# Low halves of the feed-forward weights: subtracted by GpSimd instead of VectorE

## The edit

In both feed-forward stages the subtraction that makes the low half of a G, U or D tile moves from VectorE's program to GpSimd's, with the same operands, semaphores and order of tiles. The first two tiles stand ahead of GpSimd's part of the normalization. GpSimd gets the loop over the chunks, which it did not have.

```diff
--- before.py
+++ after.py
@@ -2125,7 +2125,29 @@
 
         @block.gpsimd
         def _(pool):
+            def low(kind, x):
+                pool.wait_ge(rounded[kind], x + 1)
+                pool.tensor_tensor(wl[kind][:, :], raw[kind], wh[kind][:, :].bitcast(F32), ALU.subtract
+                                   ).then_inc(split[kind], 1)
+
+            def chunk(c, par):
+                final = at(c, CHUNKS - 1)
+                if not at(c, 0):
+                    low("D", 2 * c - 2)
+                low("G", 2 * c + 1)
+                low("U", 2 * c + 1)
+                if not at(c, 0):
+                    low("D", 2 * c - 1)
+                if not final:
+                    low("G", 2 * c + 2)
+                    low("U", 2 * c + 2)
+
+            low("G", 0)
+            low("U", 0)
             n_gpsimd(pool)
+            chunks(pool.Fori, chunk)
+            for half in range(2):
+                low("D", 2 * CHUNKS - 2 + half)
 
         @block.scalar
         def _(act):
@@ -2171,11 +2193,6 @@
 
         @block.vector
         def _(dve):
-            def low(kind, x):
-                dve.wait_ge(rounded[kind], x + 1)
-                dve.tensor_tensor(wl[kind][:, :], raw[kind], wh[kind][:, :].bitcast(F32), ALU.subtract
-                                  ).then_inc(split[kind], 1)
-
             def join(f, first=False):
                 dve.wait_ge(silu, f + 1)
                 dve.wait_ge(made["U"], f + 1)
@@ -2198,32 +2215,19 @@
                                       ).then_inc(added, 1)
 
             def chunk(c, par):
-                final = at(c, CHUNKS - 1)
-                if not at(c, 0):
-                    low("D", 2 * c - 2)
-                low("G", 2 * c + 1)
                 join(2 * c, first=at(c, 0))
-                low("U", 2 * c + 1)
                 hid(par, 0, 2 * c)
                 if not at(c, 0):
                     add(c, 0)
-                    low("D", 2 * c - 1)
-                if not final:
-                    low("G", 2 * c + 2)
                 join(2 * c + 1)
-                if not final:
-                    low("U", 2 * c + 2)
                 hid(par, 1, 2 * c + 1)
                 if not at(c, 0):
                     add(c, 1)
 
             n_vector[0](dve)
-            low("G", 0)
-            low("U", 0)
             n_vector[1](dve)
             chunks(dve.Fori, chunk)
             for half in range(2):
-                low("D", 2 * CHUNKS - 2 + half)
                 add(CHUNKS, half)
```

## The program it belongs to

```python
def swiglu(h, wg, wu, wd):
    return (jax.nn.silu(h @ wg) * (h @ wu)) @ wd

# each layer, D_MODEL = 1024, FF_DIM = 2816:
xp = xp + swiglu(rmsnorm(xp, norm_ffn[l]), w_gate[l], w_up[l], w_down[l])
xs = xs + swiglu(rmsnorm(xs, norm_ffn[l]), w_gate[l], w_up[l], w_down[l])
```

## The kernel as it stood

| what | value |
|---|---|
| time, median of 3 runs | 3105.15 us (3103.75 to 3107.74) |
| span of the profiled execution (its own time is not given apart) | 3099.2 us |
| TensorE matmul busy | 2877.3 us (93%) |
| VectorE busy | 1391.5 us (45%) |
| ScalarE busy | 726.7 us (23%) |
| GpSimd busy | 388.4 us (13%) |
| DMA | 185.06 MB, mean 60 GB/s |

### One profiled run, no edit

One profiled execution on the slowest core, in us unless ns is written; L12 is line 12 of the kernel. 1 busy time (PEld: TensorE's weight loads), 2 busy tenths in 40 slices (PEclk: granted clock), 3 DMA queues, 4 the chain that ended last, 5 costly groups with the idle time before them and its releaser, 6 DMA issues. The chain is left out here.

```text
span 3099.2 us, 39288 instructions
## 1 busy us (share of the span) xinstructions
PE 2877.3 (93%) x16603; PEld 2642.1 (85%) x16603; DVE 1391.5 (45%) x1900; ACT 726.7 (23%) x1368; POOL 388.4 (13%) x351
## 2 busy tenths in 40 slices
PE   7989999898799999999999799677889999999998
PEld 6867777674498999999999799455889999999997
DVE  4589887781223233222332544366342233223334
ACT  4433333542113111111111322221321111111110
POOL 3266124123201000000000100051010000000000
PEclk8999999999899999999999899866889999999999
DMA  5033452123402111211111111000111111211111
GB/s 176 13 105 102 134 158 92 58 98 89 137 21 69 41 41 42 62 41 42 41 44 32 39 42 37 22 14 27 58 40 49 41 42 41 61 41 41 41 48 63
DMA packets 224027, 185.06 MB, mean 60 GB/s; under 512 B 22811, under 2 KB 184879, under 8 KB 223721
## 3 DMA queue, kind: packets, MB, share of 16 engines
q1 hardware_dynamic: 216273, 160.29, 17.5%
q0 software_dynamic: 7584, 22.30, 2.3%
HBM read 151.00 MB, written 31.40 MB: 59 GB/s over the span
## 5 line engine op out<-in xcount | busy, mean ns | idle before, releaser
L2197 DVE TENSOR_TENSOR xt<-ps,xt 128x1056 f32<-128x1056 f32 x176 | 221.0, 1256 | 204.1 <-PE ps L1981 204.1
L1981 PE MATMUL ps<-ffn_high,f_whG 128*128 128x352 f32 x1056 | 230.0, 326 | 12.4 <-DVE ffn_low L1911 8.5
L1981 PE MATMUL ps<-f_hidh,f_whD 128*128 128x352 f32 x1056 | 228.6, 325 | 9.9 <-DVE f_wlD L2176 9.9
L1981 PE MATMUL ps<-ffn_low,f_whG 128*128 128x352 f32 x1056 | 229.2, 325 | 0.0
L1981 PE MATMUL ps<-f_hidh,f_wlD 128*128 128x352 f32 x1056 | 228.8, 324 | 0.0
L1981 PE MATMUL ps<-ffn_low,f_whU 128*128 128x352 f32 x1056 | 228.7, 324 | 0.0
L1981 PE MATMUL ps<-f_hidl,f_whD 128*128 128x352 f32 x1056 | 227.9, 324 | 0.0
L1981 PE MATMUL ps<-ffn_high,f_whU 128*128 128x352 f32 x1056 | 227.8, 324 | 0.0
L1981 PE MATMUL ps<-ffn_high,f_wlG 128*128 128x352 f32 x1056 | 227.4, 324 | 0.0
L1981 PE MATMUL ps<-ffn_high,f_wlU 128*128 128x352 f32 x1056 | 226.6, 323 | 0.0
L1106 PE MATMUL ps<-pe_wh,even_high 128*128 128x512 f32 (+1 forms) x504 | 204.8, 406 | 12.0 <-POOL pe_wl L807 12.0
(11 more groups left out here) (492 smaller groups left out, 4767.0 us busy)
## 6 DMA issues: line engine op xcount, KB each, us to landing
pe_raw<-in_w_in_even_dram SPq DMA_DIRECT2D x56, 256.0 KB, 3.3
ht_even<-in_w_gate_dram SPq DMA_DIRECT2D x22, 512.0 KB, 5.1
ht_even<-in_w_up_dram SPq DMA_DIRECT2D x22, 512.0 KB, 6.3
ht_even<-in_w_down_dram SPq DMA_DIRECT2D x22, 512.0 KB, 4.0
ht_odd<-in_w_gate_dram SPq DMA_DIRECT2D x22, 512.0 KB, 5.1
ht_odd<-in_w_up_dram SPq DMA_DIRECT2D x22, 512.0 KB, 5.9
ht_odd<-in_w_down_dram SPq DMA_DIRECT2D x22, 512.0 KB, 3.9
op_w<-in_w_in_odd_dram SPq DMA_DIRECT2D x16, 512.0 KB, 4.0
```

Source lines behind the costliest of these rows:

```text
L1981: last = pe.matmul(g.ps[0:out_rows, b0 + c, 0:THIRD], lhs, rhs[:, c * THIRD:(c + 1) * THIRD], start=(first and n == 0), stop=(final and n ...
L2197: dve.tensor_tensor(xv, g.ps[:, 3 * (m % 2):3 * (m % 2) + 3, 0:THIRD], xv, ALU.add).then_inc(added, 1)
```

## Expected

The prediction took TensorE to set the time in the feed-forward stages. To 3105.15 us it added 4 x 1.2 = 4.8 us for four longer tail pauses, giving 3110 us, with a range of 3105 to 3117.

## Timing with the edit

New time over old: 1.0084, so slower.

The changed kernel took 3131.93 us (median of 4 runs, 3128.02 to 3133.2) against 3104.45 us (4 runs, 3103.18 to 3107.74). The ratio is 1.0084, with a 95% interval of 1.0069 to 1.0098: slower by 21 to 30 us, where 5 us had been forecast.

What follows compares the result with a forecast made beforehand.

Steps and rivals of the forecast that it cites:

- That GpSimd and VectorE do not disturb each other: Subtractions side by side: no contention expected, as two VectorE operations took 2.53 us beside GpSimd's and 2.54 us without it.
- the 1.2 us more for each tile vanishes in 19 us of slack: Steady state of the feed-forward stages: GpSimd's longer subtraction stays hidden from TensorE for nearly all the 132 tiles.
- VectorE's relief frees nothing: Feed-forward stages: VectorE is far from full, so work taken off it frees nothing that TensorE waits for.
- nothing is won at a stage's start: Two early tiles leave VectorE, but its next operation there had waited 0.66 us for TensorE anyway, so no gain.
- The tails, 4 x 1.2 = 4.8 us: Last down weights of each stage: four TensorE pauses grow from 2.48 to about 3.7 us each, adding 4.8 us.
- The way to end slower that was named: After the four tail pauses TensorE's clock drops, some 1.7 us each, giving 3117 us; slower by over 0.2% had chance 0.28.

## Review

### Why the prediction was wrong

**The main cause.** The changed kernel is slower by 27.5 us (3131.93 against 3104.45), and most of that comes from one collision: GpSimd's subtraction of the up tile, 2.43 us, runs just when VectorE has to make the low half of the hidden rows, and that operation waits until GpSimd is done: 2.24 to 2.27 us in the median instead of 1.26. The addition of the down product behind it comes late by about a microsecond, and TensorE, which needs the PSUM banks that this addition empties, loses about half a microsecond in 38 of the chunks' halves: 38 x 0.48 = 18.2 us, and 18.5 us added up over all of them. With all low halves on GpSimd, but the up tile's started after the hidden rows' low half, that operation was back at 1.26 us, TensorE's 38 waits were gone, and the kernel took 3113.41 us against 3108.15 of the kernel before, run beside it (ratio 1.0019, 1.0009 to 1.0028). With only the up tiles on GpSimd the 38 waits were there, and the kernel took 3121.63 us (ratio 1.0048, 1.0034 to 1.0063).

**That GpSimd and VectorE do not disturb each other: wrong, and the step that failed.** The prediction argued from the start of a stage, where two VectorE operations took 2.53 us beside a GpSimd subtraction and 2.54 without it. Those VectorE operations read one of their tiles from SBUF and one from PSUM. The one that mattered, the low half of the hidden rows, reads both from SBUF, and none of the rows that the prediction used has such an operation beside a GpSimd one. The trace of the kernel before holds one, in the odd mixer, where the low half of another weight tile (`op_wl`) met a GpSimd subtraction:

```profile
1759.40 2.47 POOL L1911 TENSOR_TENSOR odd_low<-od_z,odd_high 128x1056 fp32r<-128x1056 f32 x1 [1.14 <-ACT odd_high L1924]
1760.30 2.65 DVE L2479 TENSOR_TENSOR op_wl<-op_w,op_wh 128x1024 fp32r<-128x1024 f32 x1 [0.92 <-ACT op_wh L2428]
```

```profile
L2479 DVE TENSOR_TENSOR op_wl<-op_w,op_wh x17: 224/1225/2655, 1742.3 to 1936.3; 128x1024 fp32r<-128x1024 f32 x16, 128x64 fp32r<-128x64 f32 x1
```

It took 2.65 us where the median of its line is 1.23, and ended at 1762.95, 1.08 us after GpSimd's end at 1761.87. The disturbance could have been read from the trace before the change. The other kind was not disturbed: with the up tile's subtraction moved behind the hidden rows' low half, GpSimd's 2.44 us ran beside two additions with a PSUM operand, which took 1.25 and 1.26 us.

It is a turn that is waited for, not a slower pace. In a half of the second stage of the changed kernel GpSimd's subtraction ran from 2428.14 to 2430.57, and VectorE's low half of the hidden rows, released at 2429.41, ended at 2431.69: 1.12 us after GpSimd, about its own length (1.26 us alone). It goes the other way too. In the changed kernel's first stage a down tile's subtraction followed right behind an up tile's, while VectorE's low half of the hidden rows was still waiting for its turn, and it was GpSimd that took a microsecond more. GpSimd's timeline there, and VectorE's:

```profile
993.05 2.41 POOL L2130 TENSOR_TENSOR f_wlU<-ht_even,f_whU 128x1024 fp32r<-128x1024 f32 x1 [8.33 <-ACT f_whU L2158]
995.41 3.42 POOL L2130 TENSOR_TENSOR f_wlD<-ht_even,f_whD 128x1024 fp32r<-128x1024 f32 x1
```

```profile
994.33 2.25 DVE L2207 TENSOR_TENSOR f_hidl<-ht_even,f_hidh 128x1056 fp32r<-128x1056 f32 x1 [1.15 <-ACT f_hidh L2168]
```

GpSimd's first subtraction ends at 995.46, VectorE's at 996.58 (1.12 us later), GpSimd's second at 998.83 (2.25 us later). The Trainium skill, SBUF — State Buffer, section "Who interferes with whom", says that a VectorE instruction with two SBUF inputs contends with a GpSimd instruction that reads SBUF, since its second input comes through a read interface that both share, and that one with at most one SBUF input, outside the 2-port performance modes, does not. The traces here agree on both, with 2.28 us for the one and 1.25 and 1.26 us for the other.

**That the 1.2 us more for each tile vanishes in 19 us of slack: right for the tiles, and beside the point.** The tile itself was never late: started later still, behind the hidden rows' low half, it cost TensorE no wait. But the slack that was needed was that of the operations that share the moment with it. From the end of the up product, VectorE's multiply, the up tile's low half, the hidden rows' low half and the first addition formed a chain whose end was 0.7 us ahead of TensorE's next need in the kernel before (the addition ran from 2414.93 to 2416.18, and the matmuls that need its banks began at 2416.88). A microsecond of delay overran that. About a microsecond of extra work added on VectorE ahead of the hidden rows' low half, with GpSimd out of it, made the kernel slower as well: 3127.07 us against 3108.15, with 40 such waits.

**That VectorE's relief frees nothing: right.** VectorE's busy time fell from 267 to 210 us in the first feed-forward stage and from 258 to 201 in the second, and both stages became longer.

**That nothing is won at a stage's start, where the two early tiles leave VectorE: not contradicted.** TensorE's two waits there for a low half of the normalized activations fell from 8.5 to 7.8 us, but they were 7.8 us also with the extra VectorE work alone, where the two tiles had not moved.

**The tails, 4 x 1.2 = 4.8 us: right for the pauses.** At the end of both stages TensorE waits twice for the last down weights; the four pauses grew from 9.9 to 14.4 us in all. (The prediction speaks of four in a whole stage; they are two in each, and its sum is right.) With gate and down tiles alone on GpSimd, where these pauses are TensorE's only new waits, the kernel was slower by a ratio of 1.0019 (1.0007 to 1.0031), 2 to 10 us.

**The way to end slower that was named, a clock that drops after the longer pauses: real, but not the main cause.** TensorE's granted clock does drop after some of the pauses. These are the 4 us behind the last pause of the first stage, before and after the change (length, busy times, and the granted clock in the third column from the end):

```profile
1708.75:1712.75 4.00, 4.00 (x17) 4.00 (x18) 0.00 (x0) 0.00 (x0) 0.00 (x0) 0.64 0.00 0
```

```profile
1719.44:1723.44 4.00, 4.00 (x16) 4.00 (x17) 0.00 (x0) 0.00 (x0) 0.00 (x0) 0.60 0.00 0
```

A mean of 0.64 or 0.60 is part of the stretch at the lower of the two levels, 1.2 GHz. It came after a pause of 2.48 us as well as after one of 3.61 us, in two of the four pauses of the execution before and three of the four of the changed one, at some 1.6 us each (four groups of three matmuls 0.88 apart instead of 0.48). In the changed kernel that is one more drop, against 18.2 us from the late additions. It can be more: with gate and down tiles alone on GpSimd, and with the up tile's subtraction delayed, the drop came after all four pauses of the profiled execution, for 1.5 to 2.7 us each. From the end of a stage's last up product to its last matmul TensorE took 84.1 us in the two stages of the kernel before, and 92.6 and 92.8 us in these two, 8.5 and 8.7 more, of which the pauses are 4.5. So the clock cost there about 4 us, nearly as much as the pauses; the sum of the prediction left it out, and only its range held it.

**What adds up and what stays open.** In the profiled executions the feed-forward stages account for 23.1 us: 18.2 from 38 late additions, 4.5 from the pauses, the rest within one drop of the clock. The odd mixer took 559.26 us instead of 554.24, with the same code; 3.9 of the 5.0 us are matmul time (468.75 us busy instead of 464.83), at a granted clock of 0.83 instead of 0.84. With the up tile's subtraction delayed it took 554.30 us, though GpSimd had the same work, and with the up tiles alone on GpSimd, where the collision was there, 554.10. So neither the number of GpSimd's instructions nor the collision alone brings the 5.0 us; their cause stays open, and each of these figures is from one execution. The medians leave a rest too: the kernel without the collision was 5.3 us slower than its base and the one with the up tiles alone 13.5, together 18.7 of the 27.5 us.

### What to carry to other kernels

Before work is moved to GpSimd, list the VectorE operations that will run beside it and look where their operands lie: here one with both in SBUF waited for GpSimd's end (2.28 us instead of 1.26), one with an operand in PSUM did not. Look for such a pair in the trace at hand, in any stage: here one stood in the odd mixer (2.65 us instead of 1.23). Then measure the slack of those operations, not of the tile that is moved: 19 us of slack in the tile did not help against 0.7 us in the chain beside it. Where a collision is found, moving its moment can be enough: one wait for the other engine's operation took the 38 late additions away.

### What was not expected of the hardware

- GpSimd's and VectorE's subtractions, each with both operands in SBUF, ran one after the other: VectorE's took 2.24 to 2.27 us in the median beside GpSimd's and 1.26 alone, and GpSimd's took 3.42 us instead of 2.41 when VectorE was ahead of it.
- A second GpSimd subtraction released directly behind the first did not keep VectorE out: VectorE, which had waited longer, went in between (ends at 995.46, 996.58 and 998.83 us).
- TensorE's granted clock dropped after pauses of only 2.48 us in six of twelve cases (the traces of the kernel before, of the up tiles alone and of the extra VectorE work), and after pauses of 3.61 us in eleven of twelve (the other three traces), by the matmuls' spacing, 0.88 us for three instead of 0.48.
